# Seven block products in place of eight in the second layer's feed-forward

### What does this kernel compute?

```python
for l in range(DEPTH):              # DEPTH = 2
    ...
    h = h + merged @ w_out[l]
    u = rms_norm(h, ln_ffn[l])
    h = h + (jax.nn.silu(u @ w_ffn_gate[l]) * (u @ w_ffn_up[l])) @ w_ffn_down[l]
return rms_norm(h, ln_final)[:, META_END:]
...
h = modulate(rms_norm_2(x, g_pre_ff2[l]), sh3, sc3)     # the second block's last feed-forward
f = swiglu(h, w2_gate[l], w2_up[l], w2_down[l])
```

### What does the change do?

20 of the 22 pairs of gate and up tiles of layer 1 are made by the seven block products that the last feed-forward uses; the first two pairs stay as they were. The down projection is cut into parts of 6, 8 and 8 hidden tiles. The builder `seven_products` becomes `block_products` and is called twice, for layer 1 with `scaled=True`: the sums of the input blocks are made from the unnormalised h times the gain, so VectorE multiplies the results by the norm's factor. Both feed-forwards need weight sums. GpSimd makes those of layer 1 where it made those of the last block before; those of the last block are begun in layer 1's mixing and made for the larger part (steps 6 to 32) after the four first jobs of layer 1's feed-forward. A new function `layer_block` on VectorE and ScalarE makes the input sums. The weights of the first two pairs are loaded aside, and the loads of the seven products are issued by SyncE's `stream`. Cut to its core:

```diff
-        "w_down": c(np.stack([halves(a) for a in v["w_ffn_down"]])),
+        "w_down": c(halves(v["w_ffn_down"][0])), **{f"w_down1{i}": a for i, a in enumerate(thirds(v["w_ffn_down"][1]))},
...
+        def block_products(n, first, xs, wp, down, scaled, ahead_of):
+            units, sums, steps, freed_after = [], [], [], {}
+            w = dict(n=n, first_jobs=first, units=units, steps=steps, scaled=scaled, ahead_of=ahead_of, last=None,
+                     sums=layer_sums if scaled else last_sums, lows=(0, 1, 2, 3) if scaled else (0, 4, 8, 9))
...
+            def pair_step(m):
+                q, c = m // 2, m % 2
+                at = lambda name: (S["st_made"], 7 * (2 * NSUMS * n + m) + products(m).index(name) + 1)
+                u1, u2 = unit(wp[2 * q + 2, c], KT), unit(lower_store[n][m], KT)
+                u1.done, u2.done = at("p2"), at("p4")
+                upper = part(u1)
+                twelve = lambda t: t.rearrange("p (k c) -> p k c", k=12)
+                raw, low_sums = (twelve(t) for t in sum_homes[m % 2])
+                sums_of = Part(len(splits), raw, low_sums, twelve(sum_sides[m % 2]), (sums_ready[m % 2], 16 * (m // 2 + 1 + NSUMS * n)),
+                               [sums[m - 2]] if m >= 2 else
+                               [first[-1].loads[0]] if m else ahead_of)
+                splits.append(sums_of)
+                sums.append(sums_of)
+                sums_of.done = at("p3")
+                lower = part(u2)
+                b = first[0].buf
+                a_bank, b_bank, d_bank = (2 * ((b + 2) % NB) + 1, 2 * b, 2 * b + 1) if c else (6, 7, 2 * ((b + 1) % NB) + 1)
+                return dict(m=m, q=q, c=c, units=(u1, u2), parts=[upper, sums_of, lower], banks=(a_bank, b_bank, d_bank), raw=raw,
+                            free=None, at=at, after=sums[m - 2] if m >= 2 else None, tiles=(2 * q + 2, 2 * q + 3), of=dict(
+                                p1=(a_bank, upper, 0, B1[0:4]), p5=(b_bank, sums_of, 0, made_of(T1H, T1L)),
+                                p6=(a_bank, sums_of, 4, made_of(T2H, T2L)), p2=(d_bank, upper, 4, B1[4:8]),
+                                p7=(a_bank, lower, 0, made_of(T3H, T3L)), p3=(b_bank, sums_of, 8, B2[4:8]),
+                                p4=(a_bank, lower, 4, made_of(T4H, T4L))))
+            made_at = first_made + [(S["hidden_ready"], hidden0 + t - 1) for t in range(2, FT)]
+            m = 0
+            for d, (a, z) in enumerate(DOWN_PARTS):
+                ends = d == len(DOWN_PARTS) - 1
+                while m < z - 2:
+                    steps.append(pair_step(m))
+                    m += 1
...
+        def layer_products(ly):
+            x = parts(each(H), each(UR), each(YR), ly["norm_ffn"]["ready"], TOKENS, gain=gain("ln_ffn", ly["l"]))
+            wp, xs = ins["w_pair"][ly["l"]], tiles_of(x, range(KT))
+            f = dict(norm=ly["norm_ffn"], x=x)
+            f["first"] = [apart(wp[i, c], KT, P, con_r[:, 384 + 1024 * (2 * i + c):1408 + 1024 * (2 * i + c)],
+                                5136 + 1024 * (2 * i + c)) for i in range(2) for c in range(2)]
+            js = [split_job(ld, range(KT), 0, xs, TOKENS) for ld in f["first"]]
+            js[-1].bank = 1
+            f["first_at"] = 16 * landed[NS]
+            w = f["products"] = block_products(0, js, xs, wp, "w_down1", True, [ly["out"][-1].loads[0]])
+            f["ready"] = [st["job"].freed for st in w["steps"] if st["m"] is None and st["n"] == len(DOWN_PARTS) - 1]
+            shift[0] = -len(loads) % NS
+            return f
...
-            ly["ffn"] = ffn(ly["norm_ffn"], YR, ins["w_pair"][l], ins["w_down"][l], pieces, "h_done", ada=l == 0,
-                            scaled=gain("ln_ffn", l))
+            ly["ffn"] = layer_products(ly) if l else ffn(ly["norm_ffn"], YR, ins["w_pair"][l], ins["w_down"], pieces, "h_done",
+                                                         ada=True, scaled=gain("ln_ffn", l))
...
-                    block_sums((9, 30)[ly["l"]] + n)
+                    layer_step((9, 30)[ly["l"]] + n)
+                    if ly["l"] and n >= 3:
+                        block_sums(n - 3, ins["w2_pair"], 1)
...
+                full(pool, w1["first_jobs"][-1])
...
+                for step in range(6, 3 * NSUMS + 3):
+                    block_sums(step, ins["w2_pair"], 1)
...
+            layer_step = lambda step: block_sums(step, ins["w_pair"][1], 0)
...
-                    ffn(ly["ffn"], ada=l == 0)
+                    if l == 0:
+                        ffn(ly["ffn"], ada=True)
+                        continue
+                    for i, j in enumerate(w1["first_jobs"]):
+                        split_lin(j, f1["x"]["is_low"] if i == 0 else ())
+                        if i == 0:
+                            mean_square(f1["norm"])
+                    pe.wait_ge(S["mean_read"], f1["norm"]["n"] + 1)
+                    seven_products(w1)
...
+                        wait(pe, w["value"](m - 1, 0))
                         if st["c"]:
-                            pe.wait_ge(S["hidden_ready"], hidden0 + 2 * st["q"])
+                            pe.wait_ge(S["hidden_ready"], w["hidden0"] + 2 * st["q"])
+                        elif w["scaled"]:
+                            wait(pe, w["value"](m - 1, 1))
                         else:
-                            pe.wait_ge(S["act_ready"], silu0 + 3 * st["q"])
+                            pe.wait_ge(S["act_ready"], w["silu0"] + 3 * st["q"])
...
+                        if c and w["scaled"]:
+                            wait(act, w["value"](m, 1))
+                            A(left, left, ACT.Silu, scale=-1.0).then_inc(S["act_ready"], 1)
...
+                        if w["scaled"]:
+                            dst = H[:, st["k"], META:L].unsqueeze(1)
+                            if added_last is not None:
+                                wait(dve, added_last)
+                            added_last = st["job"].freed
+                            link(V.tensor_tensor(spare, acc(st["job"]), RINV[:, META:L].unsqueeze(1), ALU.mult))
+                            V.tensor_tensor(dst, dst, spare, ALU.add).then_inc(S["h_done"], 1)
+                            continue
...
+                    scaled = w["scaled"] and not c
+                    if w["scaled"] and c:
+                        wait(dve, gate_left[0])
+                        V.tensor_tensor(left, gate_left[1], r0, ALU.mult).then_inc(S["st_value"], 1)
                     made("p2")
-                    dve.wait_ge(S["st_copied"], 4 * m + 1)
+                    wait(dve, w["copied"](m, 1))
                     V.tensor_tensor(one, one, PS[:, d_bank, 0:HT], ALU.add).then_inc(S["st_value"], 1)
-                    dve.wait_ge(S["st_copied"], 4 * m + 4)
-                    V.tensor_tensor(LEFT[c], LEFT[c], RIGHT[c], ALU.add).then_inc(S["st_value"], 1)
+                    wait(dve, w["copied"](m, 4))
+                    if scaled:
+                        link(V.tensor_tensor(LEFT[c], LEFT[c], RIGHT[c], ALU.add))
+                        V.tensor_tensor(LEFT[c], LEFT[c], r1, ALU.mult).then_inc(S["st_value"], 1)
+                    else:
+                        V.tensor_tensor(LEFT[c], LEFT[c], RIGHT[c], ALU.add).then_inc(S["st_value"], 1)
                     made("p3")
-                    V.tensor_tensor(two_of, two_of, PS[:, b_bank, 0:HT], ALU.add).then_inc(S["st_value"], 1)
+                    if scaled:
+                        gate_left = st["at"]("p4"), PS[:, a_bank, 0:HT]
+                        wait(dve, w["value"](m, 1))
+                        link(V.tensor_tensor(two_of, two_of, PS[:, b_bank, 0:HT], ALU.add))
+                        V.tensor_tensor(TOP[0], TOP[0], RINV[:, META:L], ALU.mult).then_inc(S["st_value"], 1)
+                    else:
...
+            def layer_block(n, then, weighted):
+                w, g = w1, gain("ln_ffn", 1)
+                made, high = (lambda i: wait(dve, w["t_made"][i])), w["t_high"]
+                (x1, _, _), (x2, _, _), (x3, _, _), (x4, _, _) = w["sums"]
+                h0, h1 = (H[:, :, a:z] for a, z in SPANS)
+                g1, g2 = (g[:, a:a + 4].unsqueeze(2).to_broadcast([P, 4, HT]) for a in (0, 4))
+                link(V.tensor_tensor(x1, h0[:, 0:4, :], h1[:, 0:4, :], ALU.subtract))
+                V.tensor_tensor(x1, x1, g1, ALU.mult).then_inc(S["u_ready"], 1)
+                link(V.tensor_tensor(x3, h1[:, 4:8, :], g2, ALU.mult))
+                made(0)
+                V.scalar_tensor_tensor(out=x2, in0=x1, scalar=-1.0, in1=x3, op0=ALU.mult, op1=ALU.subtract
+                                       ).then_inc(S["u_ready"], 1)
+                low_sum(high[0:1], *w["sums"][0])
+                link(V.tensor_tensor(x4, h1[:, 0:4, :], g1, ALU.mult))
+                made(1)
+                V.tensor_tensor(x3, x3, x4, ALU.subtract).then_inc(S["u_ready"], 1)
+                made(2)
+                link(V.tensor_tensor(x4, h0[:, 4:8, :], g2, ALU.mult))
```

(194 more changed lines are left out.)

155 lines of the change are left out of this document (81 added, 74 removed).

### What does the profiler show before the change?

One profiled execution on the slowest core, in us unless ns is written; L12 is line 12 of the kernel. 1 busy time (PEld: TensorE's weight loads), 2 busy tenths in 40 slices (PEclk: granted clock), 3 DMA queues, 4 the chain that ended last, 5 costly groups with the idle time before them and its releaser, 6 DMA issues.

```text
span 3002.0 us, 54787 instructions
## 1 busy us (share of the span) xinstructions
PE 2946.1 (98%) x22880; PEld 2614.5 (87%) x22880; DVE 1819.3 (61%) x3530; ACT 1073.5 (36%) x1900; POOL 301.8 (10%) x530
## 2 busy tenths in 40 slices
PE   9999999999999999999999999999999999999998
PEld 8777999999999998789999788887888885799997
DVE  5564677557777746556765453556636555685565
ACT  4655222232212236552323321224222232664353
POOL 0241333000000021422210000000000000000000
PEclk9999999999999999999999999999999999999999
DMA  6613544245555575322214232332324431134442
GB/s 207 182 49 93 153 127 117 78 142 160 187 190 175 207 211 136 87 74 74 66 64 149 92 102 88 95 102 83 115 91 135 139 127 43 57 115 157 147 171 87
DMA packets 97547, 365.58 MB, mean 122 GB/s; under 512 B 12520, under 2 KB 14952, under 8 KB 92312
## 3 DMA queue, kind: packets, MB, share of 16 engines
q1 hardware_dynamic: 63000, 245.77, 24.9%
q0 software_dynamic: 34304, 116.32, 13.6%
HBM read 351.42 MB, written 61.82 MB: 138 GB/s over the span
## 4 chain that ended last, share of the span: by engine, by line
PE 90%; DVE 4%; ACT 4%; issue 1%; DMA 1%; POOL 0%; DVEq 0%; ACTq 0%; SPq 0%; POOLq 0%
PE acc L1318 16%; PE acc L1319 16%; PE acc L1320 16%; PE acc L1771 5%; PE acc L1772 5%; PE acc L1773 5%; PE acc L2027 2%; PE acc L2028 2%; PE acc L2029 2%; ACT temps L2397 2%; PE acc L1646 2%; PE acc L1587 1%; PE acc L1353 1%; PE acc L2045 1%; PE acc L1837 1%
## 5 line engine op out<-in xcount | busy, mean ns | idle before, releaser
L2169 ACT ACTIVATE toep_r<-ring 128x1024 fp32r<-128x1024 f32 (+2 forms) x276 | 320.1, 1160 | 495.0 <-PE acc L1320 495.0
L1319 PE MATMUL acc<-normed_r,toep_r 128*128 128x264 f32 (+2 forms) x1472 | 495.1, 336 | 0.0
L2824 DVE TENSOR_TENSOR ring_r<-ring,toep_r 128x1024 fp32r<-128x1024 f32 (+2 forms) x272 | 367.4, 1351 | 145.7 <-ACT toep_r L2169 145.1
L1318 PE MATMUL acc<-mixed_r,toep_r 128*128 128x264 f32 (+1 forms) x1056 | 341.6, 323 | 0.1
L1320 PE MATMUL acc<-work_r,ring_r 128*128 128x512 f32 (+2 forms) x1028 | 340.5, 331 | 0.0
L1320 PE MATMUL acc<-mixed_r,ring_r 128*128 128x264 f32 (+1 forms) x1056 | 339.0, 321 | 0.0
L1318 PE MATMUL acc<-work_r,toep_r 128*128 128x264 f32 (+2 forms) x938 | 311.5, 332 | 0.0
L1319 PEld LDWEIGHTS acc<-normed_r,toep_r 128*128 128x128 f32 x1472 | 277.0, 188 | 30.5 <-issue 0.2
L1771 PE MATMUL acc<-residual_r,toep_r 128*128 128x264 f32 (+1 forms) x1024 | 301.5, 294 | 1.6 <-DVE mixed L3180 1.6
L1772 PE MATMUL acc<-normed_r,toep_r 128*128 128x264 f32 (+1 forms) x1024 | 292.9, 286 | 0.0
L1773 PE MATMUL acc<-residual_r,ring_r 128*128 128x264 f32 (+1 forms) x1024 | 292.1, 285 | 0.0
(11 more groups left out here) (559 smaller groups left out, 6730.4 us busy)
## 6 DMA issues: line engine op xcount, KB each, us to landing
ring<-in_w_pair SPq DMA_DIRECT2D x148, 512.0 KB, 3.6
ring<-in_w_gb SPq DMA_DIRECT2D x64, 640.0 KB, 4.0
ring<-in_w_down SPq DMA_DIRECT2D x48, 704.0 KB, 4.1
sums_store<-in_w_pair POOLq DMA_DIRECT2D x40, 512.0 KB, 7.9
extra<-in_w_ada POOLq DMA_DIRECT2D x18, 1024.0 KB, 6.0
toep<-in_w_ada POOLq DMA_DIRECT2D x18, 1024.0 KB, 6.3
ring<-in_w_tm SPq DMA_DIRECT2D x24, 512.0 KB, 5.8
ring<-in_w_out SPq DMA_DIRECT2D x24, 512.0 KB, 3.7
```

Source lines behind the costliest of these rows:

```text
L1318: mm(out, wh, xh[:, a:z], start=i == 0, stop=False)
L1319: mm(out, wh, xl[:, a:z], start=False, stop=False)
L2169: A(high(ld), slot(ld), ACT.Copy).then_inc(S["w_high"], 1)
L2824: V.tensor_tensor(low(ld), slot(ld), high(ld), ALU.subtract).then_inc(S["w_low"], 1)
```

### How long did it take before?

| | |
|---|---|
| time, median of 3 runs | 3005.97 us (2999.24 to 3006.64) |
| profiled execution, its own time | 3003.97 us |
| its span | 3002.0 us |
| TensorE (PE) busy | 2946.1 us, 98% |
| TensorE weight loads (PEld) | 2614.5 us, 87% |
| VectorE (DVE) busy | 1819.3 us, 61% |
| ScalarE (ACT) busy | 1073.5 us, 36% |
| GpSimd (POOL) busy | 301.8 us, 10% |
| granted TensorE clock, mean | 0.993 of full speed |
| DMA queues, share of 16 engines' time | SyncE's loads (q1) 24.9%, GpSimd's (q0) 13.6% |
| chain that ended last | PE 90%, DVE 4%, ACT 4%, issue 1%, DMA 1% |

### What happened to the run time?

The kernel now needs 0.66% more time.

The changed kernel takes 3025.66 us (median of 4 runs, 3020.9 to 3027.86) where the kernel before took 3006.3 us beside it (4 runs, 2999.24 to 3009.27): a ratio of 1.0066, 95% interval 1.0044 to 1.0087. It is slower by some 19 us, and the forecast was 16 us faster.

What follows compares the result with a forecast made beforehand. TensorE was taken to bound the kernel where the change acts. Gross gain 22 us, less 2 us for VectorE passes and 4 us for DMA sharing, net 16 us: 3,006 - 16 = 2,990 us, range 2,978 to 3,003.

Steps and rivals of the forecast that it cites:

- the gain of the block products: Layer 1's feed-forward: 960 matmuls (220 us) give way to 1,680 of 256 columns (198 us), gross gain 22 us.
- VectorE's passes: Layer 1's feed-forward: some fifteen passes of 1.2 us, mostly hidden, cost 2 us; scaling by the norm costs nothing.
- the price of sharing the DMA engines, 4 us: Layer 1's feed-forward: loads of stored sums share DMA engines with GpSimd's transfers for the last block; 4 us taken off.
- The slower landing: Loads beside GpSimd's transfers land later: 512 KB took 5.8 us for w_tm against 3.7 for w_out.
- the forecast's own 4.4 + 2 us: Stored sums, 4.4 us from issue to landing in the last block, come 2 us later in the rival case.
- The rival outcome in the prediction: Late sums block ScalarE's copies in each of 20 steps: 40 us lost against 22 gained, 3,024 us; slower 0.11.

### Why was the prediction wrong?

**The main cause.** Layer 1's feed-forward now runs beside the DMA transfers with which GpSimd builds the last block's weight sums. In that stretch the loads of its own stored sums land 6.8 to 7.3 us after their issue instead of 4.4 us. ScalarE and VectorE each work through one list in order, and both had the split of that load (its high and its low part) ahead of copies and sums of the current step, so TensorE waited at most steps: 19 waits for such copies in 20 steps, and 27.5 us idle from 1700 to 2000 us. It takes both, the traffic and the order, and two runs that remove one of them each show it. With the same transfers started after this feed-forward the kernel took 2988.57 us. With the transfers left where the change has them, and the split of the late load moved behind the step's own copies and sums on both engines (on ScalarE also that of the load next to it), it took 2988.4 us. The changed kernel took 3025.66 us and the kernel before 3004.63 to 3006.3 us. The traffic is harmless beside loads that are issued further ahead: eight products beside the same kind of transfers took 3005.12 us, with TensorE busy 300 of 300 us.

**Right: the gain of the block products.** 960 matmuls of 512 columns at 0.229 us replaced by 1,680 of 256 columns at 0.118 us were to save 22 us. The stretches below lie between the same two matmuls, one behind 1,600 us and one behind the feed-forward, in the kernel before, in the changed kernel with the late transfers started behind this feed-forward, and in the changed kernel (columns: stretch, us, busy time and instructions of PE, PEld, DVE, ACT and POOL, granted clock, DMA share, GB/s):

```profile
1603.03:2029.41 426.38, 426.29 (x1932) 350.00 (x1931) 202.75 (x257) 113.67 (x131) 3.30 (x6) 1.00 0.32 104
```

```profile
1602.77:2011.58 408.81, 405.78 (x2653) 368.51 (x2652) 276.95 (x384) 175.01 (x254) 3.26 (x6) 1.00 0.43 148
```

```profile
1600.36:2046.10 445.74, 417.17 (x2653) 378.13 (x2651) 277.86 (x384) 175.62 (x254) 65.78 (x73) 0.97 0.77 224
```

Without the stalls TensorE was busy 20.5 us less than before (426.29 - 405.78), near the 22 us forecast, and idle 3.0 us, where it had been idle 0.1 us. That is 17.6 us less for the stretch, and the kernels without the stalls took 16 to 18 us less than the one before (3004.63 - 2988.57 and 3004.63 - 2986.23).

**Right: VectorE's passes.** The input sums, their parts and the scaling by the norm were to cost 2 us at the start and nothing later. VectorE's busy time in the 300 us rose from 138.8 us to 207.5 us, and TensorE still had 297.02 us when the late transfers were left out; 1.7 of the 3.0 us of idle time then stood in the first 25 us (23.27 us busy).

**Wrong: the price of sharing the DMA engines, 4 us.** The stored sums of the new place share the DMA engines with GpSimd's transfers, and 4 us were taken off for that. It was 37 us (3025.66 - 2988.57), or 35 us when each is set against the kernel before in its own round (19.4 slower and 16.1 faster). The slower landing was foreseen about rightly: 2 us more, from weight loads of the mixing that run beside such transfers and took 5.8 us against 3.7; the measured delay was 2.4 to 2.9 us. What failed was to take such a delay as mostly hidden. The time that a load has was not counted. The load of a step's sums is issued when p3 of the step two before is done. From there to the product that waits for the copy behind the split (p7 of the step between) TensorE has five products of 12 matmuls (p4, p1, p5, p6 and p2), 60 x 0.118 = 7.1 us, and ScalarE needs 1.49 us for the split and 0.38 us for the copy. That leaves the load some 5.2 us, an estimate. The trace bears it out: a load of 6.12 us left TensorE idle for 0.97 us and one of 7.45 us for 1.69 us, so some 5.2 and 5.8 us would have cost nothing. A landing after 4.4 us fits into that, and the forecast's own 4.4 + 2 us does not. The forecast leaned on the last block, where the same scheme loses little; but there no GpSimd transfer runs beside it, and its sums land in 4.4 us.

The rival outcome in the prediction described this mechanism, a late load that blocks ScalarE in each step, and gave 40 us and 3,024 us for it, with a chance of 0.11. That its number came so near is in part luck: it had 2 us of waiting in each of 20 steps, where the trace has 27.8 us in 19 waits, and the clock, which it did not have, made up much of the rest.

**Not foreseen: the clock.** The 37 us are not idle time alone. In the stretches above the changed kernel has the same matmuls as the one with the transfers behind the feed-forward, and TensorE is idle 25.5 us longer (28.57 against 3.03) and busy 11.4 us longer (417.17 against 405.78), together 36.9 us. The granted clock explains the longer busy time: from 1700 to 2000 us it was 0.93 or 0.86 in five of the twelve windows of 25 us and 1.00 in the others, 0.49 x 25 = 12 us of full-speed time. Over the whole span the busy times differ by 5.5 us only (2933.8 against 2928.3), since earlier in the profiled executions the changed kernel was granted more of the clock (1.00 against 0.98 from 1100 to 1200 us and from 1300 to 1400 us, where both do the same work). Windows of 2.5 us in the changed kernel show one such fall (columns as above):

```profile
1807.50:1810.00 2.50, 2.39 (x21) 2.18 (x19) 0.85 (x1) 0.00 (x0) 0.00 (x0) 1.00 1.04 362
1810.00:1812.50 2.50, 0.00 (x0) 0.00 (x0) 0.00 (x0) 0.99 (x1) 0.41 (x1) 0.89 0.78 294
1812.50:1815.00 2.50, 1.59 (x7) 1.62 (x8) 1.98 (x2) 0.77 (x2) 1.43 (x2) 0.50 0.62 107
1815.00:1817.50 2.50, 2.50 (x14) 2.50 (x13) 0.87 (x3) 1.63 (x3) 0.00 (x0) 0.50 1.04 172
1817.50:1820.00 2.50, 2.50 (x18) 2.50 (x18) 0.99 (x2) 0.00 (x0) 0.00 (x0) 0.75 0.72 226
1820.00:1822.50 2.50, 2.50 (x24) 2.50 (x23) 2.43 (x5) 0.69 (x2) 2.12 (x3) 1.00 0.88 283
```

TensorE has nothing to do for some 3.5 us, the clock falls to 0.50 of full speed (1.2 in place of 2.4 GHz), and while it stays there a stretch of 2.5 us holds 14 matmuls, where one at the full clock holds 24. The Trainium skill, "TensorE: Matmul & The Clock Gate", section "HAM oscillation — how this bites in real kernels", describes this pattern, a wait for DMA after which the next matmuls start at half speed. This trace agrees, with the rows above; here TensorE waits for a copy that stands behind a late load.

**On the sharing itself.** In the changed kernel, from 1700 to 2025 us, GpSimd's queue took 53.1% of the 16 DMA engines' time and SyncE's 37.0%, and every kind of SyncE's loads landed later in the median than without GpSimd's. The Trainium skill, "DMA: Bandwidth & Descriptors", section "Issuing engines are not separate DMA queues", says that transfers of all issuing engines run on the same 16 DMA engines and interleave; the traces agree, with 4.4 us grown to 6.8 and 7.3 us.

### What carries over to other kernels?

Before background transfers are moved beside a stream of loads, work out for the load with the least time ahead of it how late it may land: from its issue to the first instruction behind it, on any engine that works in order, that the bottleneck engine waits for. Here that was some 5.2 us, with loads of 4.4 us alone and of 6.8 to 7.3 us beside the transfers. A split or cast of prefetched data belongs behind the current step's own copies and sums; here that order was worth 37 us (3025.66 to 2988.4 us) at a DMA share of 0.92. When one such wait is moved and the time hardly changes, look in the waits for the next place with the same load ahead of it before concluding that bandwidth is short.

### What was not expected of the hardware?

- With the split behind the step's own copies and sums, DMA engines at 0.92 of their time still delivered everything in time: landings were 50 to 80% longer (4.4 to 6.6 and 8.0 us), and TensorE was busy 297.63 of 300 us.
- GpSimd's transfers, copies and accumulating ones within HBM, cost more engine time per byte than SyncE's loads: 53.1% for 38.02 MB against 37.0% for 44.05 MB from 1700 to 2025 us, 1.40% against 0.84% per MB by the bytes that the queues record. Its packets were also smaller (38.02 MB in 14477, 2.6 KB each, against 44.05 MB in 11088, 4.0 KB each). Whether the accumulating transfers or the packets make the difference was not tried.
- The clock took nearly a third of the loss (11.4 of 36.9 us between the same two matmuls), from waits of which the longest was 4.8 us.
